# Matrix inversion inside a recurrence: 16-bit matrices stored as 128x128 block diagonals of two heads, in place of two 64x64 quarter-array products

**Profiler page.** How to read it: one execution, slowest core, us unless ns; L and a number is a source line. 1 busy time by engine, 2 the same in 40 slices (tenths; PEclk the granted TensorE clock), 3 DMA queues, 4 the chain that set the end, 5 groups by cost and what they waited for, 6 DMA issues and landing times.

```text
span 2125.2 us, 42655 instructions
## 1 busy us (share of the span) xinstructions
PE 2028.3 (95%) x16558; PEld 1629.9 (77%) x16558; DVE 1421.8 (67%) x2272; ACT 1004.1 (47%) x1765; POOL 174.2 (8%) x183
## 2 busy tenths in 40 slices
PE   6999999988988889999999999999999999999998
PEld 4877777777777776888888888888667778887876
DVE  7788888876666664555653656699777776445355
ACT  6666666645666655342331323442665434233233
POOL 5230000001333222200000000000000000000000
PEclk9999999999999999999999999999999999999999
DMA  4445555653333322233333333333113323333332
GB/s 123 119 143 174 163 172 177 187 127 74 93 77 92 86 60 72 80 94 103 90 99 90 99 99 89 99 89 99 40 50 101 98 60 89 99 89 92 96 88 80
DMA packets 395952, 215.19 MB, mean 101 GB/s; under 512 B 85136, under 2 KB 374312, under 8 KB 395816
## 3 DMA queue, kind: packets, MB, share of 16 engines
q1 hardware_dynamic: 395608, 213.18, 35.0%
q10 hardware_dynamic: 208, 0.06, 0.0%
HBM read 181.68 MB, written 31.52 MB: 100 GB/s over the span
## 4 chain that ended last, share of the span: by engine, by line
PE 86%; DVE 7%; ACT 3%; issue 3%; DMA 1%; SPq 1%; POOL 0%; DVEq 0%; ACTq 0%; POOLq 0%
PE bank L1912 24%; PE bank L1914 23%; PE bank L1913 23%; PE bank L596 3%; PE bank L573 1%; PE bank L604 1%; PE bank L506 1%; PE bank L520 1%; PE bank L547 1%; PE bank L1108 1%; PE bank L526 1%; ACT inv L821 1%; PE bank L539 1%; DVE inv L922 1%; PE bank L553 1%
## 5 line engine op out<-in xcount | busy, mean ns | idle before, releaser
L1912 PE MATMUL bank<-xl,w_hi 128*128 128x512 f32 x1568 | 619.1, 395 | 7.7 <-DVE xl L2634 2.7
L1914 PE MATMUL bank<-xl,w_hi 128*128 128x512 f32 x1568 | 610.9, 390 | 0.0
L1913 PE MATMUL bank<-xl,w_lo 128*128 128x512 f32 x1568 | 610.6, 389 | 0.0
L1558 ACT ACTIVATE w_hi<-w_raw 128x1024 fp32r<-128x1024 f32 x278 | 292.4, 1052 | 357.6 <-PE bank L1914 353.2
L2203 DVE TENSOR_TENSOR w_lo<-w_raw,w_hi 128x1024 fp32r<-128x1024 f32 x278 | 342.7, 1233 | 106.5 <-ACT w_hi L1558 99.8
L1912 PEld LDWEIGHTS bank<-xl,w_hi 128*128 128x128 f32 x1568 | 294.3, 188 | 95.1 <-issue 25.4
L1914 PEld LDWEIGHTS bank<-xl,w_hi 128*128 128x128 f32 x1568 | 294.3, 188 | 62.0
L1913 PEld LDWEIGHTS bank<-xl,w_lo 128*128 128x128 f32 x1568 | 294.5, 188 | 59.3 <-issue 0.5
L1912 PE MATMUL bank<-xh,w_hi 128*128 128x512 f32 x448 | 183.6, 410 | 11.0 <-DVE xh L2208 10.7
L1914 PE MATMUL bank<-xh,w_hi 128*128 128x512 f32 x448 | 176.0, 393 | 0.0
L1913 PE MATMUL bank<-xh,w_lo 128*128 128x512 f32 x448 | 175.9, 393 | 0.0
(11 more groups left out here) (385 smaller groups left out, 3173.5 us busy)
## 6 DMA issues: line engine op xcount, KB each, us to landing
w_raw<-in_a_w_in SPq DMA_DIRECT2D x64, 512.0 KB, 4.2
w_raw<-in_b_w_in SPq DMA_DIRECT2D x64, 512.0 KB, 4.1
w_raw<-in_w_ffn_up SPq DMA_DIRECT2D x42, 512.0 KB, 4.0
w_raw<-in_w_in SPq DMA_DIRECT2D x36, 512.0 KB, 3.8
w_raw<-in_a_w_out SPq DMA_DIRECT2D x16, 512.0 KB, 4.1
w_raw<-in_b_w_out SPq DMA_DIRECT2D x16, 512.0 KB, 3.9
w_raw<-in_w_ffn_down SPq DMA_DIRECT2D x16, 512.0 KB, 4.1
d_g<-sq SPq DMA_DIRECT2D x16, 256.0 KB, 2.3
```

The source lines that it names most:

```text
L1558: A(w_hi[0:rows, slot, 0:nkb, 0:ncol], w_raw[0:rows, slot, 0:nkb, 0:ncol], ACT.Copy).then_inc(s_hi, units)
L1912: mm(outp, wh, xlo, start=start, stop=False)
L1913: mm(outp, wl, xhi, start=False, stop=False)
L1914: return mm(outp, wh, xhi, start=False, stop=stop)
```

**Timings so far.**

- time, median of 3 runs (lowest, highest): 2128.8 us (2127.84, 2129.37)
- the profiled execution, span: 2125.2 us
- busy share PE, PEld, DVE, ACT, POOL: 95%, 77%, 67%, 47%, 8%
- PE matmuls in the program: 16558
- chain that ended last: PE, DVE, ACT, issue: 86%, 7%, 3%, 3%
- stretch of the recurrence: about 433 to 810 us
- in it, 580 to 625 us: busy PE, DVE, ACT, POOL: 38.45, 28.28, 26.59, 13.85 us

**Task.**

```python
def step(S, inp):
    r_t, w_t, k_t, v_t, kk_t, kka_t = inp
    sa = jnp.einsum('bhvk,bhk->bhv', S, kk_t)
    S = (S * w_t[:, :, None, :]
         - sa[..., None] * kka_t[:, :, None, :]
         + v_t[..., None] * k_t[:, :, None, :])
    y_t = jnp.einsum('bhvk,bhk->bhv', S, r_t)
    return S, y_t
_, ys = lax.scan(step, S0, (...))
```

**Change tried.** The 16-bit matrices `nix16` and `nixlo16` become `nixd` and `nixlod`, whose chunk is 128x128 with the two heads' blocks on its diagonal and zeros in its corners. The products that have them as weights are one full-array matmul for each chunk in place of two 64x64 ones, and the diagonal's product is one in place of two. DVE and POOL write the two diagonal blocks by one instruction for each head where one instruction wrote both; POOL clears the corners once, ahead of the recurrence. The buffers' places are shifted for this (left out below).

```diff
+        nixd = [over("nixd0", [P, NCH, P], F16)]
...
-        nix16 = [over(f"nix16_{a}", [P, NCH, C], F16) for a in range(2)]
+        nixd.append(over("nixd1", [P, NCH, P], F16))
...
-        nixlo16, w16 = ([over(f"{n}_{a}", [P, NCH, C], F16) for a in range(2)] for n in ("nixlo16", "w16"))
+        nixlod = [over(f"nixlod{a}", [P, NCH, P], F16) for a in range(2)]
+        w16 = [over(f"w16_{a}", [P, NCH, C], F16) for a in range(2)]
...
             def diagonal(n, twice):
 
-                for hs in rows:
-                    mm(bank[n][hs, 0:4 * C], (two16 if twice else one16)[hs, hs], eyes4[hs], start=True, stop=False,
-                       skip_group_check=True)
+                mm(bank[n][:, 0:4 * C], (two16 if twice else one16)[:], eyes4, start=True, stop=False,
+                   skip_group_check=True)
+
+            def both_heads(n, lhsT, rhs_, stop=True):
+
+                g = GROUPS[n][1]
+                for c in range(4):
+                    last = mm(bank[n][:, c * C:(c + 1) * C], lhsT[:, 4 * g + c, :], rhs_[:, 4 * g + c, :], start=False,
+                              stop=stop, skip_group_check=True)
+                return last
 
             def first_inverse(t):
                 pe.wait_ge(R["turned_copied"], TURNED[3] * (t + 1))
                 pe.wait_ge(R["products_masked"], 4 * (t + 1))
                 for n, (a, g) in enumerate(GROUPS):
-                    pe.wait_ge(R["q0_made"], 4 * t + n + 1)
+                    pe.wait_ge(R["q0_made"], 8 * t + 2 * n + 2)
                     each(n, 0, inv2[a][:, 1], eyes16).then_inc(R["r0_summed"], 1)
...
                 for n, (a, g) in enumerate(GROUPS):
                     inverse_ready(t, level - 1, n)
                     diagonal(n, True)
-                    each(n, 0, nix16[a], inv2[a][:, 0], start=False).then_inc(R["v_summed"], 1)
+                    both_heads(n, nixd[a], inv2[a][:, 0]).then_inc(R["v_summed"], 1)
...
                 for n, (a, g) in enumerate(GROUPS):
-                    pe.wait_ge(R["low_made"], 2 * t + a + 1)
+                    pe.wait_ge(R["low_made"], 4 * t + 2 * a + 2)
                     inverse_ready(t, 5, n)
                     diagonal(n, False)
-                    each(n, 0, nixlo16[a], inv2[a][:, 0], start=False, stop=False)
-                    each(n, 0, nix16[a], inv2[a][:, 0], start=False).then_inc(R["e_summed"], 1)
+                    both_heads(n, nixlod[a], inv2[a][:, 0], stop=False)
+                    both_heads(n, nixd[a], inv2[a][:, 0]).then_inc(R["e_summed"], 1)
...
                 a, cr, (p0, p1) = group(n)
                 dve.wait_ge(R["nix_made"], 8 * t + 2 * n + 2)
-                TT(nix16[a][:, cr, :], nix[a][:, cr, :], eyes[:, cr, :], ALU.subtract).then_inc(R["nix16_made"], 1)
+                if t == 0 and n < 2:
+                    dve.wait_ge(R["corners_zeroed"], n + 1)
+                for hs in halves:
+                    TT(nixd[a][hs, cr, hs], nix[a][hs, cr, :], eyes[hs, cr, :], ALU.subtract).then_inc(
+                        R["nix16_made"], 1)
                 TT(st_q[t % 2][C:P, a, cr, 0, :], p0[C:P, :, 0, :], wide(strict, C, P, 4), ALU.mult)
                 TT(st_q[t % 2][0:C, a, cr, 2, :], p1[0:C, :, 1, :], wide(strict, 0, C, 4), ALU.mult)
-                dve.wait_ge(R["nix16_made"], 4 * t + n + 1)
-                TT(inv2[a][:, 1, cr, :], nix16[a][:, cr, :], bmask[:, 0, :].unsqueeze(1).to_broadcast([P, 4, C]),
-                   ALU.mult).then_inc(R["q0_made"], 1)
+                for h, hs in enumerate(halves):
+                    dve.wait_ge(R["nix16_made"], 8 * t + 2 * n + h + 1)
+                    TT(inv2[a][hs, 1, cr, :], nixd[a][hs, cr, hs], bmask[hs, 0, :].unsqueeze(1).to_broadcast([C, 4, C]),
+                       ALU.mult).then_inc(R["q0_made"], 1)
...
             def low_part(t, a):
 
-                gp.wait_ge(R["nix16_made"], 4 * t + 3 + a)
+                gp.wait_ge(R["nix16_made"], 8 * t + 6 + 2 * a)
                 o(G.tensor_tensor(nix[a][:], nix[a][:], eyes[:], ALU.subtract))
-                G.tensor_tensor(nixlo16[a][:], nix[a][:], nix16[a][:], ALU.subtract).then_inc(R["low_made"], 1)
+                for h, hs in enumerate((slice(0, C), slice(C, P))):
+                    G.tensor_tensor(nixlod[a][hs, :, hs], nix[a][hs], nixd[a][hs, :, hs], ALU.subtract).then_inc(
+                        R["low_made"], 1)
+                    gp.wait_ge(R["low_made"], 4 * t + 2 * a + h + 1)
...
+            gp.wait_ge(s_unit, U_MIX + 3 * (CI - 1) + 2)
+            for m in nixd:
+                gt.memset(m[:], 0.0).then_inc(R["corners_zeroed"], 1)
             gp.wait_ge(s_spill, SPILL_MIX + SPILL_TILE * CI)
+            for m in nixlod:
+                o(gt.memset(m[:], 0.0))
             recurrence_gpsimd(gp, o)
```

More of the change, by code:

```diff
@@ L259, in program @@
         nix = [over(f"nix{a}", [P, NCH, C]) for a in range(2)]
-        nix16 = [over(f"nix16_{a}", [P, NCH, C], F16) for a in range(2)]
+        rhs = over("rhs", [P, 2, C])
         inv2 = [over(f"inv2_{a}", [P, 2, NCH, C], F16) for a in range(2)]
         st_pc = [over(f"st_pc{n}", [P, 2, NCH]) for n in range(3)]
-        assert spot <= big_at + 2 * 32768
+        nixd.append(over("nixd1", [P, NCH, P], F16))
+        assert spot <= big_at + 2 * 32768, spot
         spot = big_at + 2 * 32768
@@ L276, in program @@
         tt = [over(f"tt{n}", [P, 2, NCH, C]) for n in range(2)]
-        nixlo16, w16 = ([over(f"{n}_{a}", [P, NCH, C], F16) for a in range(2)] for n in ("nixlo16", "w16"))
-        rhs = over("rhs", [P, 2, C])
+        nixlod = [over(f"nixlod{a}", [P, NCH, P], F16) for a in range(2)]
+        w16 = [over(f"w16_{a}", [P, NCH, C], F16) for a in range(2)]
         yr_a = over("yr_a", [P, T])
-        assert spot <= hT_end
+        assert spot <= hT_end, (spot, hT_end)
         st_g = [rstd[:, 0, :], rstd[:, 1, :]]
@@ L446, in program @@
         R = {n: sem(n) for n in (
-            "keys_loaded", "values_loaded", "ends_loaded",
+            "keys_loaded", "values_loaded", "ends_loaded", "corners_zeroed",
             "products_summed", "products_masked", "turned", "turned_copied", "nix_made", "nix16_made", "q0_made",
@@ L892, in recurrence_vector @@
             incl, strict = masks[:, 0:C], masks[:, P:P + C]
+            halves = [slice(0, C), slice(C, P)]
             dve.wait_ge(s_const, 3)
```

**Outcome.** Change in run time: +0.47%.

The changed kernel takes 2138.45 us (median of 4 runs, 2136.57 to 2139.33) against 2128.74 us beside it: ratio 1.0047, 95% interval 1.0033 to 1.0062, that is 9.7 us slower. The profiled execution's span went from 2125.2 to 2137.5 us.

What follows compares the result with a forecast made beforehand. The prediction took PE, DVE and ACT to end the wait in turn, in one fixed order. It summed 21 + 3 - 4 = 20 us slower, so 2149 us, 8 times in 10 between 2132 and 2164.

Steps and rivals of the forecast that it cites:

- the 20 us of the sum: Whole kernel: 21 us for DVE's instructions plus 3 us for disturbance by POOL less 4 us of issue gaps, giving 2149 us.
- Four full-array products take as long on the array as eight quarter-array ones: PE's chain of waits: four full-array products add the same 0.12 us as eight 64x64 ones; the diagonal's 256 columns stay.
- The issue gaps shrink with the number of PE instructions: PE: instructions fall by about an eighth of a pair's, saving some 0.5 us a pair, 4 us over 8 pairs.
- DVE's doubled instructions add 0.84 us a group: DVE's rounding and first mask: 3.4 us more a pair, some 0.8 us hidden in idle time, leaving 21 us over 8 pairs.
- Being caught by POOL's work adds 3 us: DVE: twice as many instructions can be stretched by POOL twice as often, adding 0.4 us a pair, 3 us.
- POOL's own extra instruction has room until the residual: POOL: its extra operation has room until the residual, and no time is added to the sum for it.
- If only the issue saving showed: Rival: DVE's additions fit its idle time as PE sets the pace, about 2122 us; chance of over 0.2% faster 0.12.

**Why the prediction missed by half.**

The main cause of the measured outcome: two effects of about 30 us nearly cancel. The split DVE and POOL instructions alone made the kernel 34.7 us slower (2164.58 us), and the full-array products alone, with a fixed matrix in place of the inverse's, made it 28.5 us faster (2101.4 us); together they measured 9.7 us slower (2138.45 us). The direction was forecast, and 2138.45 lies in the range of 2132 to 2164, but the 20 us of the sum were twice what came. That it fell into the range is luck: in the recurrence's stretch the growth was 47.7 us where 24 were forecast, and the saving 36.9 us where 4 were, and the two errors went opposite ways.

- *Four full-array products take as long on the array as eight quarter-array ones, 0.12 us, and the diagonal is unchanged.* Right: 0.12 and 0.11 us in the chain of waits after the change.
- *The issue gaps shrink with the number of PE instructions, by an eighth, 4 us in all.* This step failed, and it is the one that halved the result. In the chain of waits, issue fell from 10.2% of 378 us to 3.8% of 389 us, from 38.6 to 14.8 us, and the full-array products alone saved 28.5 us. The gaps were taken as a fixed toll for each instruction. The runs show them as a lack of supply: 37 of the kernel's 40 issue waits ended 1.24 to 1.57 us after a packet of 16 KiB had landed on the instruction queue, and after the change 5 such waits were left. A gap is the time between PE's end with one block and the arrival of the next. With fewer instructions for the same work a block lasts PE longer, so the gap can close as a whole, and not by an eighth. In the Newton levels 2 to 5 of the fifth pair of tiles, 82 of 544 matmuls fewer are 15%, and 16.63 us became 13.93, 16% less, with PE busy for 14.26 and then for 13.78 us. That the two shares agree is chance: PE hardly waits any more in the second figure, so it is the array's own time and not the count that ends it there. An estimated 20.5 us of extra array time without further instructions cost the kernel before nothing (2127.6 us against 2130.49), while it made the changed one 8.6 to 10.3 us slower. The term should have been the gaps themselves, 38.6 us, closed as far as the lower count allows.
- *DVE's doubled instructions add 0.84 us a group, of which DVE's own idle time hides 0.8 us a pair, leaving 21 us.* Right in mechanism and size: 64 more instructions at 0.42 us are 27 us, less 8 times 0.8 us.
- *Being caught by POOL's work adds 3 us.* Mis-sized. The two DVE operations average 558 and 738 ns in place of an undisturbed 420; over 64 of each that is 29 us of waiting, against 14 us before (590 and 692 ns over 32 of each). So 15 us were added, not 3. The stage in which the products are formed and masked grew by 35 us, and 21 and 15 us account for that within the reading.
- *POOL's own extra instruction has room until the residual.* Right for POOL, wrong for the kernel: with that instruction left whole and all else changed, the time was 2131.43 us, 7.0 us less, because a longer POOL holds up DVE, and DVE is what the stage waits for. It is part of the 15 us.
- *A low clock was not in the sum.* PE now waits 2.4 to 3.6 us for DVE at the end of the stage of products in seven of the eight pairs, and behind it the granted clock was 0.75 of full in the fifth pair where it was 1.00. The start of the inversion with level 1 went from 47.9 to 60.3 us over 8 pairs; with the full-array products alone, and so without the longer wait, it took 48.1 us. That is 12 us. With POOL's instruction left whole, the same stretch took 5.79 and 6.71 us in the two pairs where the clock was full, and 6.93 to 8.28 us in five where it was 0.61 to 0.76 of full. So the clock can carry most of the 12 us.
- *If only the issue saving showed, the time would be about 2122 us.* With the 4 us of the sum it would be 2125 us; the working gives no source for the rest.

With the sizes as measured, the growth is 35.3 + 12.4 us and the saving 27.9 + 6.6 + 2.4 us, in levels 2 to 5, the residual correction and the passage to the next pair: the stretch grows by 10.8 us. Of the 27.9 us in levels 2 to 5, 20.9 come with the full-array products alone; with the split instructions alone 5.0 us went there, and in the fifth pair one more block of instructions was in store when the levels began. The fall of issue in the chain, 23.8 us, is not all of the 36.9 us saved. In the kernel before, levels 2 to 5 of the second, third and eighth pair ran at a granted clock of 0.91, 0.82 and 0.90, in the changed one at 1.00; that is some further us, and the rest is not accounted for.

The Trainium skill describes the supply in "Runtime: NRT & Kernel Launch", section "Instruction fetch mechanics": instructions come in blocks of 16 KiB, 256 at a time, by a queue of their own, and crossing a block is "mostly hidden". The blocks agree with this case: the instruction queue moved 101 packets and 1.65 MB before, 92 and 1.51 MB after, and 2176 PE instructions fewer are 8.5 blocks. That it is hidden does not hold here, where issue was 38.6 us of the chain.

A DVE operation that reads two buffers is stretched beside POOL's work: in the fifth pair two masks on 64 partitions took 2.00 and 2.17 us beside POOL's instructions and 0.86 us without them. The Trainium skill, "SBUF — State Buffer", section "SBUF: two separate sides", says that a DVE operation with two SBUF inputs and a GpSimd operation that reads SBUF exclude each other for the whole instruction. The trace agrees with it.

Left open: the split instructions alone and the full-array products alone add up to 6.2 us, 3.5 us less than the change, and no run says why. The full-array products were tried alone with a fixed matrix only. The clock's share was read from stages at either level and not tried by itself. What sets the time from one block's arrival to the next was not tried either.

**What to carry to other kernels.**

Where a straight-line stage of small matmuls shows issue gaps of about 1 us, look whether they end behind the arrival of a block of instructions. If they do, a cut in the number of PE instructions can take most of the gaps away (here 38.6 us shrank to 14.8 with an eighth fewer), and extra array time may be free until they are used up. Do not pay for fewer PE instructions with more instructions on the engine that ends the stage before: here one engine's saving of 28.5 us was outweighed by 34.7 us on the other. Count the instructions of an engine with slack too, if it can hold up the one without.

**What the runs showed of the hardware.**

- A 64-partition DVE instruction took as long as a 128-partition one of the same columns: 0.43 us for two SBUF inputs and 256 columns.
- A 128x128 16-bit weight load (104 ns) was no longer than a 64x64 one (113 ns), and with 64 columns to stream four full-array pairs still added 0.12 us.
- Going from a full-array matmul to 128x64 column halves and back doubled what the group added, 0.23 to 0.46 us, with the same data.
- An estimated 20.5 us of array time, worked out from 192 passes of 256 columns, were free in a kernel whose levels kept PE's matmuls busy for 86% (14.26 of 16.63 us).
- PE resumed 1.24 to 1.57 us after a 16 KiB packet of instructions had landed, in 37 of 40 issue waits; where two blocks in a row showed one, they were 250 to 256 PE instructions apart.
